# The last three FFN down slabs of each layer, taken token tile by token tile

## The diff under test

The order of the last slabs of an FFN layer was: gate 9, up 9, down 8, gate 10, up 10, down 9 and down 10, the last two token tile by token tile. It becomes: gate 9, up 9, gate 10, up 10, then down 8, 9 and 10, all three for the first tile and then all three for the second. The loads follow this order. Hidden parts rotate over three places instead of two. The helper `row_last_two` becomes `row_last`, which takes any number of slabs; its other callers pass two, as before.

```diff
+LAST_CHUNKS = range(FF_CHUNKS - 3, FF_CHUNKS)
+def ffn_slab(l, chunk):
+    return Slab(FFN[l] + 3 * chunk - 1 - (chunk == FF_CHUNKS - 1))
...
-                for j in range(FF_CHUNKS - 1):
-                    n = Slab(FFN[l] + 2 + 3 * j)
-                    load(n, cols(ffn_w_in[l], j * 256 + 256), as_cols)
-                    load(n + 1, cols(ffn_w_in[l], j * 256 + (D_FF + 256)), as_cols)
-                    load(n + 2, rows(ffn_w_out[l], j), as_rows)
-                load(Slab(FFN[l] + 3 * FF_CHUNKS - 1), rows(ffn_w_out[l], FF_CHUNKS - 1), as_rows)
+                for chunk in range(1, FF_CHUNKS):
+                    n = ffn_slab(l, chunk)
+                    load(n, cols(ffn_w_in[l], chunk * 256), as_cols)
+                    load(n + 1, cols(ffn_w_in[l], chunk * 256 + D_FF), as_cols)
+                    if chunk < FF_CHUNKS - 2:
+                        load(n + 2, rows(ffn_w_out[l], chunk - 1), as_rows)
+                for j in range(FF_CHUNKS - 3, FF_CHUNKS):
+                    load(Slab(FFN[l] + 2 * FF_CHUNKS + j), rows(ffn_w_out[l], j), as_rows)
...
-            def row_last_two(n, banks, parts, parts_next, wait_next, meanwhile=None, at=None):
+            def row_last(n, banks, parts, waits, meanwhile=None, at=None):
                 for t in range(ST):
...
+                    for s, part in enumerate(parts):
+                        if t == 0 and s in waits:
+                            waits[s]()
+                        for c in range(2):
+                            last = row_part(n + s, banks, part, t, c, False, s == len(parts) - 1)
+                            if t == 1 and c == 1:
+                                last.then_inc(slab_done, 1)
+                            elif s == len(parts) - 1:
+                                last.then_inc(acc_done, 1)
+                            if meanwhile and (t, s, c) == at:
+                                meanwhile()
...
-                    down(n + 2, base + chunk, (chunk - 1) % 2, reduce_tile if turns else None)
-                chunk = FF_CHUNKS - 1
-                n = Slab(FFN[l] + 3 * chunk - 1)
-                gate_up(n, base + chunk)
-                pe.wait_ge(hid_lo_ready, base + chunk)
-                row_last_two(n + 2, FF_ACC, hidden_parts((chunk - 1) % 2), hidden_parts(chunk % 2),
-                             lambda: pe.wait_ge(hid_lo_ready, base + chunk + 1),
-                             (lambda: turn_raw(4, 0)) if l else None, (1, 1, 0))
+                    if chunk < FF_CHUNKS - 2:
+                        down(n + 2, base + chunk, (chunk - 1) % 3, reduce_tile if turns else None)
+                gate_up(ffn_slab(l, FF_CHUNKS - 1), base + FF_CHUNKS - 1)
+
+                def hidden_of(chunk):
+                    return lambda: pe.wait_ge(hid_lo_ready, base + chunk + 1)
+
+                row_last(Slab(FFN[l] + 3 * FF_CHUNKS - 3), FF_ACC, [hidden_parts(c % 3) for c in LAST_CHUNKS],
+                         dict(enumerate(map(hidden_of, LAST_CHUNKS))), (lambda: turn_raw(4, 0)) if l else None, (1, 2, 0))
...
-                    gated(n)
+                    gated(ffn_slab(l, chunk))
...
-                    hidden_hi(base + chunk + 1, chunk % 2)
+                    hidden_hi(base + chunk + 1, chunk % 3)
...
-                def hidden(chunk):
+                def hidden(chunk, up):
                     dve.wait_ge(silu_ready, chunk + l + 1)
-                    dve.wait_ge(slab_done, n.plus(2))
+                    dve.wait_ge(slab_done, up.plus(1))
```

More of the change, by code:

```diff
@@ L910, in _ @@
                 pe.wait_ge(o_ready, PAIRS * l + 3)
-                row_last_two(n + 2, OP_ACC[l], heads(2), heads(3), lambda: pe.wait_ge(o_ready, PAIRS * l + 4))
+                row_last(n + 2, OP_ACC[l], (heads(2), heads(3)), {1: lambda: pe.wait_ge(o_ready, PAIRS * l + 4)})
                 turn_first(2 * l + 1)
@@ L1004, in _ @@
             pe.wait_ge(mix_ready, 2)
-            row_last_two(Slab(MIX_OUT + 2), FF_ACC, mixed(2), mixed(3), lambda: None, lambda: turn_raw(5, 0), (1, 0, 0))
+            row_last(Slab(MIX_OUT + 2), FF_ACC, (mixed(2), mixed(3)), {}, lambda: turn_raw(5, 0), (1, 0, 0))
             H0 = DEPTH * FF_CHUNKS
@@ L1029, in _ @@
             pe.wait_ge(hid_lo_ready, H0 + UP_CHUNKS - 1)
-            row_last_two(n, FF_ACC, hidden_parts((UP_CHUNKS - 2) % 3), hidden_parts((UP_CHUNKS - 1) % 3),
-                         lambda: pe.wait_ge(hid_lo_ready, H0 + UP_CHUNKS))
+            row_last(n, FF_ACC, (hidden_parts((UP_CHUNKS - 2) % 3), hidden_parts((UP_CHUNKS - 1) % 3)),
+                     {1: lambda: pe.wait_ge(hid_lo_ready, H0 + UP_CHUNKS)})
             pe.wait_ge(p_lo_ready, 1)
@@ L1907, in _ @@
                         split_lo(n + 4)
-                    hidden(base + chunk + 1)
+                    hidden(base + chunk + 1, ffn_slab(l, chunk) + 1)
                     if last:
-                        hidden_lo(base + chunk + 1, chunk % 2)
+                        hidden_lo(base + chunk + 1, chunk % 3)
                     split_lo(n + 5)
```

## What the kernel has to compute

```python
def swiglu(h, w_in, w_out):
    g, u = jnp.split(h @ w_in, 2, axis=-1)
    return (jax.nn.silu(g) * u) @ w_out

def first_block(x, c, ...):
    for i in range(DEPTH):            # DEPTH = 2
        ...
        h = rms_norm(x, norm_g[i, 2]) * (1.0 + sc_f) + sh_f
        x = x + g_f * rms_norm(swiglu(h, ffn_w_in[i], ffn_w_out[i]), norm_g[i, 3])
    return x
```

## The kernel as it stood

| | before |
|---|---|
| median time of 3 runs | 970.51 us |
| the profiled execution: time | 970.51 us |
| the profiled execution: span in the trace | 968.7 us |
| TensorE matmuls (PE) busy | 908.3 us (94%) |
| Vector (DVE) busy | 682.4 us (70%) |
| Scalar (ACT) busy | 506.0 us (52%) |
| granted TensorE clock, mean | 0.989 |
| longest group of PE waits (PE L749 <- DVE yg L1590, one wait) | 20.3 us |
| chain of waits: share of PE | 81% |

### Its profile

The page is one execution under the profiler, slowest core; times in us unless marked ns, Lnnn a source line. Parts: engine busy times, 40 slices in busy tenths (PEclk is TensorE's granted clock), DMA queues, the critical chain, the costliest instruction groups (busy, mean ns, idle before and its releaser), DMA issues.

```text
span 968.7 us, 14460 instructions
## 1 busy us (share of the span) xinstructions
PE 908.3 (94%) x5987; PEld 832.1 (86%) x5987; DVE 682.4 (70%) x903; ACT 506.0 (52%) x800; POOL 45.4 (5%) x102
## 2 busy tenths in 40 slices
PE   0799999999999999999999999999969999999996
PEld 0799987999999988997789999998958899999974
DVE  5769976887878767998776664556866855554565
ACT  2445555643434466877574433445693744444554
POOL 2301010010000100000001000000000000000000
PEclk9999999999999999999999999999979999999998
DMA  8999882898887945766369555562335566556611
GB/s 335 308 368 330 314 272 76 287 374 294 296 295 248 339 131 185 250 226 215 125 207 336 190 180 178 198 222 88 131 110 195 195 199 192 197 174 226 204 50 43
DMA packets 125763, 212.75 MB, mean 220 GB/s; under 512 B 4753, under 2 KB 93954, under 8 KB 125698
## 3 DMA queue, kind: packets, MB, share of 16 engines
q1 hardware_dynamic: 113362, 164.63, 50.1%
q0 software_dynamic: 12336, 47.20, 13.8%
HBM read 210.75 MB, written 1.06 MB: 219 GB/s over the span
## 4 chain that ended last, share of the span: by engine, by line
PE 81%; ACT 8%; DVE 5%; DMA 3%; issue 1%; SPq 0%; DVEq 0%; ACTq 0%
PE ps L598 24%; PE ps L599 24%; PE ps L600 24%; DMA raw<-in_moba_w_qkv 2%; DVE ada_sum L1526 1%; DMA ada_raw<-in_ada_w 1%; DVE w_lo L1508 1%; ACT w_hi L1076 1%; ACT yg L1119 1%; PE ps L649 1%; ACT w_hi L1077 1%; PE ps L727 1%; PE ps L858 1%; PE ps L651 1%; PE ps L655 1%
## 5 line engine op out<-in xcount | busy, mean ns | idle before, releaser
L1508 DVE TENSOR_TENSOR w_lo<-raw,w_hi 128x1024 fp32r<-128x1024 f32 x288 | 339.3, 1221 | 129.1 <-ACT w_hi L1076 129.1
L598 PE MATMUL ps<-h_hi,w_hi 128*128 128x256 f32 x1144 | 324.9, 284 | 0.0
L600 PE MATMUL ps<-h_hi,w_lo 128*128 128x256 f32 x1144 | 323.7, 283 | 0.0
L599 PE MATMUL ps<-h_lo,w_hi 128*128 128x256 f32 x1144 | 323.7, 283 | 0.0
L1076 ACT ACTIVATE w_hi<-raw 128x1024 fp32r<-128x1024 f32 x145 | 153.0, 1055 | 227.1 <-PE ps L600 191.4
L598 PEld LDWEIGHTS ps<-h_hi,w_hi 128*128 128x128 f32 x1144 | 219.6, 192 | 1.3
L599 PEld LDWEIGHTS ps<-h_lo,w_hi 128*128 128x128 f32 x1144 | 219.5, 192 | 1.3
L600 PEld LDWEIGHTS ps<-h_hi,w_lo 128*128 128x128 f32 x1144 | 219.4, 192 | 0.0
L1077 ACT ACTIVATE w_hi<-raw 128x1024 fp32r<-128x1024 f32 x145 | 151.6, 1046 | 0.0
L598 PE MATMUL ps<-w_hi,o_hi 128*128 128x512 f32 x264 | 105.6, 400 | 7.2 <-DVE o_lo L2032 7.2
L599 PE MATMUL ps<-w_lo,o_hi 128*128 128x512 f32 x264 | 104.7, 396 | 0.0
(11 more groups left out here) (298 smaller groups left out, 1064.0 us busy)
## 6 DMA issues: line engine op xcount, KB each, us to landing
raw<-in_ffn_w_in SPq DMA_DIRECT2D x40, 1024.0 KB, 5.8
ada_raw<-in_ada_w POOLq DMA_DIRECT2D x31, 1024.0 KB, 6.2
raw<-in_ffn_w_out SPq DMA_DIRECT2D x22, 1024.0 KB, 5.0
raw<-in_w_up SPq DMA_DIRECT2D x16, 1024.0 KB, 5.3
raw<-in_w_down SPq DMA_DIRECT2D x16, 1024.0 KB, 5.0
raw<-in_moba_w_qkv SPq DMA_DIRECT2D x12, 1024.0 KB, 8.7
raw<-in_diff_w_qkv SPq DMA_DIRECT2D x10, 1024.0 KB, 5.3
yg<-in_ada_w POOLq DMA_DIRECT2D x9, 1024.0 KB, 5.9
```

Source lines behind the costliest of these rows:

```text
L598: T.matmul(out_ap, hi_s, hi_m, start=start, stop=False, skip_group_check=True)
L599: T.matmul(out_ap, hi_s, lo_m, start=False, stop=False, skip_group_check=True)
L600: return T.matmul(out_ap, lo_s, hi_m, start=False, stop=stop, skip_group_check=True)
L1508: V.tensor_tensor(w_lo[:, n.place, part], raw[:, n.raw_place, part], w_hi[:, n.place, part].bitcast(F32), ALU.subtract).then_inc(ready, 1)
```

## Expected

TensorE, busy 94% of the span, sets the pace, so only its waits at the two FFN tails can move. 3.8 + 2.8 + 0.6 = 7.2 us slower; predicted 977.2 us, between 974.0 and 980.5.

## Timing with the edit

Change in run time: +1.1%.

The changed kernel took 980.63 us (median of four runs, 980.47 to 980.90) against 970.80 us for the kernel before in the same comparison: a ratio of 1.0107, 95% interval 1.0089 to 1.0124. It is slower, by about 9.8 us. The forecast was slower, to 977.2 us with a range up to 980.5 us: the direction was right, the size a third too small. The profiled executions show the same: their spans are 968.7 us before and 978.9 us after, 10.2 us apart.

A forecast was written before the change was run, and what follows sets the result against it.

The forecast's parts named there:

- a clock drop in the longer pause: TensorE's longer pause at the FFN tails: a clock drop there may add some time; no size given.
- The split of slab 34 moves from the end of the up slabs to four half slabs later: Scalar, FFN tail: the split waits for down slab 8's place, released 10.9 us after the last up slab.
- The first tile's chain: FFN tail: the first root ends 0.2 us before TensorE's end instead of 4.2 us, so 4.0 us later.
- Restart of layer 0: Layer 0's tail: scaled tokens were ready just when TensorE ended, so TensorE's restart slips 3.8 us.
- 2.8 us lost in layer 1: Layer 1's tail: 0.9 us of slack between the update of x and the transposes leaves some 2.8 us lost.
- 0.3 us a layer: Inside the FFN: low half of chunk 10's product comes after about 5.7 us, needed after 5.5 us; about 0.3 us.
- Gate 10 behind up 9: Inside the FFN: chunk 10's gate columns need chunk 9's product, but four gate-row matmuls between cover it.
- waits of the second tile that might shrink: FFN tails: the second tile's waits may give back a little; no size given.
- The other side: Both tails: if slab 34's split did not hold Scalar, they hide some 2 us more, 966.5 us; faster: 0.06.

## Looking back

### Why the prediction was right in its direction and too small in its size

The main cause of the measured outcome: in each FFN layer Scalar, which takes its instructions in order, stands before its split of slab 34 (the second weight slab of the stage behind the FFN) until down slab 8 has been used for its second token tile (the hold, below), and the norm of the first tile stands behind that split. With this split moved behind the first tile's norm, and the order of the slabs left as the change has it, the kernel took 972.0 us instead of 980.6 us. With the hold alone put into the kernel before, it took 978.5 us instead of 970.8 us.

The step that failed is the clock: the prediction named a clock drop in the longer pause and gave it no time. The runs showed 2.2 us for it behind the two pauses, and 1.5 us more in the attention of layer 1. A half slab below is the part of a down slab that serves one token tile, and the mixing stage is the first stage of the second block. A granted clock of 1.00 is 2.4 GHz, one of 0.50 is 1.2 GHz.

- **The split of slab 34 moves from the end of the up slabs to four half slabs later.** Right. It was said to start 10.9 us after the last up slab; in the trace after, Scalar idled 6.61 us ahead of it and it started at 351.62 us, 11.6 us after the first down matmul (340.03 us). The Trainium skill, in "TensorE: Matmul & The Clock Gate", under the architectural detail on engine queue depths, says that Scalar and Vector take their queues strictly first in, first out; the trace agrees, as the squares of y had their data and began only after the held split (6.61 us idle, then split, table load and squares without a gap).
- **The first tile's chain would be 4.0 us later against TensorE.** Right. The root of the first tile's norm ended 4.2 us ahead of the transposes before; after, it ended at 356.59 us, 0.2 us ahead of the end of TensorE's down matmuls.
- **Restart of layer 0 3.8 us later, and 2.8 us lost in layer 1, beside 0.3 us a layer for the late low part of chunk 10's product: 7.2 us.** As a chain the sum was right. With both pauses filled by matmuls on zeros, which take the clock out behind them, the restart of layer 0 comes 4.3 us later than before (363.79 against 359.49 us), where 4.1 us were summed, and layer 1's tail adds 2.7 us (the lag on the kernel before grows from 5.9 to 8.6 us over it), where 3.1 us were summed: 7.0 us together. Two of its parts were off and offset each other. The small waits cost 0.6 us a layer, as the kernel with the split moved shows, and not 0.3 us: that for the low part (two matmuls that otherwise start 0.23 us apart stood 0.51 us apart, 345.27 to 345.78 us), the one of the next point, and the slower first matmuls behind each. That leaves 3.7 us for the hold in layer 0, and 2.1 us in layer 1, where 2.8 us were put.
- **Gate 10 behind up 9 is covered by the four matmuls of the gate row, which stand between the two slabs.** Nearly: the first gate matmul started 0.30 us behind the last of the four (328.12 to 328.42 us) instead of 0.23 us.
- **"A clock drop in the longer pause may add some."** This is the term that was mis-sized. Behind both pauses the granted clock fell for a while to 1.2 GHz (0.66 over the 5 us and 0.64 over the 4.8 us behind them, 1.00 before the change). With matmuls on zeros in the pauses it stayed at 1.00, and the rows show what that gave back: 0.8 us in layer 0 and 1.4 us in layer 1. (The kernel as a whole took 977.4 us instead of 980.6 us; the last 1 us of these 3.2 us came back in the mixing stage and is not the pauses' clock.) The pauses were worked out beforehand (the restart of layer 0 3.8 us late), and so was the fact that TensorE's work right behind them is dense; a bound from matmuls at half speed could have been put into the sum. The forecast instead stood 0.5 us below its own sum (970.5 and 7.2 are 977.7, and it said 977.2), for waits of the second tile that might shrink; the lag did not change over the second tile of layer 0 (5.24 us).
- **A third fall of the clock, in the attention of layer 1, was not foreseen.** At 459.7 us, behind an idle of 1.21 us that was there before the change too, the matmuls of the changed kernel ran at the low clock and the lag grew by 1.5 us. In the traces it fell in the changed kernel, with the hold alone and with the pauses filled, and did not in the kernel before nor with the split moved: one trace each. What decides it was not settled.
- **The other side (the hold is not there, both tails hide 2 us more, 966.5 us)** was tried by moving the split: 972.0 us. That rival would have been wrong in its own terms. The longer lead of the first tile hides nothing, since the 3.3 us between the last down matmul and the restart are transposes, scaling and splitting that need TensorE first. The aim of more lead was met by the kernel before already.

The terms add up to what was measured: 7.0 us of chain, 2.2 us of clock behind the pauses, 1.5 us of clock in the attention, less 0.6 us given back in the mixing stage, are 10.1 us, and the spans of the two traces are 10.2 us apart. That the forecast of 7.2 us for the chain came so near the 7.0 us is in part luck, since its errors in the small waits and in layer 1 offset each other.

So of the 9.8 us, 8.6 us came with the held split. The traces put 2.2 us of it on the clock behind the pauses; whether the 1.5 us in the attention follow from the hold too isn't shown. The 1.2 us left (972.0 against 970.8 us) lie within the uncertainty of that comparison (ratio 0.9996 to 1.0023); the small waits, 0.6 us in each layer, are what the traces show for it.

The Trainium skill says in the same page, under "The HAM clock gate", that the array's clock is held down unless recent activity releases it. The traces agree in kind: filling the pauses with matmuls on zeros kept 1.00 where 0.66 and 0.64 had been.

### What to carry to other kernels

When the order of consumption changes in a ring of buffers, work out anew when each place comes free, and then look at what stands behind the refill in the queue of the engine that does it: here a split that could wait (moved behind the norm, it cost nothing that could be measured) stood ahead of the one chain that TensorE was about to need. A head start is worth only as much as the work that it can really take off the end; look first whether that chain ends before or after the busy engine, since before this change the lead was already just enough. And price a new pause of TensorE twice, once as the wait, and once, as an upper bound, as the matmuls behind it at half speed: here 2.2 us on top of 5.85 us of pauses.

### What the runs showed of the hardware

- A pause of 2.35 us was enough for the clock to fall behind it in the changed kernel, and one of 2.30 us at the same place, with the hold alone, left it at 1.00. A pause of 1.21 us in the attention was followed by 0.58 granted in one kernel and by 1.00 in another. The length of the idle time in front does not alone decide it.
- A stretch of low clock that no edit touches moves single traces against each other. In the first attention's end the stretch from 145 to 155 us had a granted clock of 0.83 before and after the change, 0.66 with the split moved, 0.69 with the hold alone and 1.00 with the pauses filled. The kernel with the split moved came into it 0.6 us behind the kernel before and out of it 2.2 us behind; the one with the pauses filled came in 1.6 us behind and out level. Lags of single traces are best compared from a common row on, not from their start.
- Runs of the kernel before went from 968.3 to 973.0 us. That the clock makes this spread isn't shown: the mean granted clock does not order them (968.3 us at 0.986, 970.1 us at 0.991, 972.4 us at 0.981, 973.0 us at 0.988).
